# Gate and up weights of a mixture of experts, read as four adjacent rows per partition

### Which function is being tuned?

```python
h = adaln(x, norm2_g, shift2, scale2)            # rmsnorm(x, g) * (1 + scale) + shift
def grouped_moe(h, router_w, router_bias, w_gate, w_up, w_down):
    # 16 experts; a softmax router names one of 4 groups per token, then the top 2 experts in it
    def expert_block(args):
        xb, e = args
        hid = jax.nn.silu(xb @ w_gate[e]) * (xb @ w_up[e])     # (tokens, 2048) @ (2048, 1024)
        return hid @ w_down[e]                                 # (tokens, 1024) @ (1024, 2048)
x = x + gate2 * grouped_moe(h, ...)
```

### Which lines change?

A chunk of gate or up weights is still the same 512 rows, 2 MB in one piece. Before, partition p received rows p, 128 + p, 256 + p and 384 + p as four packets of 4096 B; now it receives rows 4p to 4p + 3, one packet of 16384 B. So tile `kt` of the features is now every fourth feature of 512, from `kt % 4` on. Everything that names expert features follows: `x1` is read with a step of four floats in the gather, the router's transposes and the sums of shift and scale; `router_w` is read as four adjacent rows per partition; and `norm2_g` is brought in as 4 rows of 512 and transposed in four small pieces. The down weights, the number of transfers and the products stay as they are.

```diff
+ADJ = 4
+def feature(kt):
+    first = ADJ * P * (kt // ADJ)
+    return slice(first + kt % ADJ, first + ADJ * P, ADJ)
...
-        NPAR = 116
+        NPAR = 100
...
-            sp.dma_start(mem[100:116, XG:XG + P], norm2_g.rearrange("b (k p) -> (b k) p", p=P)).then_inc(ev("params_in"), 16)
+            sp.dma_start(mem[0:KT // ADJ, XG + 2 * P:XG + (2 + ADJ) * P], norm2_g.rearrange("b (i c) -> (b i) c", c=ADJ * P))\
+              .then_inc(ev("params_in"), 16)
...
                 if j < 8:
-                    w, first, pitch, width = (moe_w_gate, moe_w_up)[j % 2], (j // 2) * 512 * FF, FF, FF
+                    w, first, width, adj = (moe_w_gate, moe_w_up)[j % 2], (j // 2) * 512 * FF, FF, ADJ
                 else:
-                    w, first, pitch, width = moe_w_down, (j - 8) * 2 * P * D, D, D
-                tiles = SLOT // width
-                src = bass.AP(w.tensor, start + first, [[pitch, P], [P * pitch, tiles], [1, width]])
-                dst = at((j % NSLOT) * SLOT, SLOT).rearrange("p (k n) -> p k n", n=width)
+                    w, first, width, adj = moe_w_down, (j - 8) * 2 * P * D, D, 1
+                run = adj * width
+                src = bass.AP(w.tensor, start + first, [[run, P], [P * run, SLOT // run], [1, run]])
+                dst = at((j % NSLOT) * SLOT, SLOT).rearrange("p (k n) -> p k n", n=run)
...
+            nc.scalar.activation(cols[:, c_n2:c_n2 + 16].rearrange("p (i s) -> p s i", s=ADJ),
+                                 bank(6)[:, 2 * P:2 * P + 16].rearrange("p (s i) -> p s i", s=ADJ), ACT.Copy)\
+              .then_inc(ev("n2_ready"), 1)
...
-            act.dma_start(rw, router_w.rearrange("(k p) n -> p k n", p=P)).then_inc(ev("small_in"), 16)
+            act.dma_start(rw.rearrange("p (i s) n -> p i (s n)", s=ADJ), router_w.rearrange("(i p s) n -> p i (s n)", p=P, s=ADJ)).then_inc(ev("small_in"), 16)
...
+            n2 = KT // ADJ
+            for r in range(ADJ):
+                ins = tr(bank(6)[:, 2 * P + r * n2:2 * P + (r + 1) * n2], params_n2[0:n2, r::ADJ], ident[0:n2, 0:n2])
...
-                        ins = mm(bank(7)[:, 16 * (n - 1) + j:16 * (n - 1) + j + 1], a[:, j * P:(j + 1) * P],
+                        ins = mm(bank(7)[:, 16 * (n - 1) + j:16 * (n - 1) + j + 1], a[:, feature(j)],
...
-                                     x1[:, t, kt * P:(kt + 1) * P], ident)
+                                     x1[:, t, feature(kt)], ident)
...
-                        ins = mm(o, x1[:, t, kt * P:(kt + 1) * P],
+                        ins = mm(o, x1[:, t, feature(kt)],
                                  pos1h[:, t, :], start=(t == 0), stop=(t == NT - 1))
```

More of the change, by code:

```diff
@@ L136, in trunk @@
         params = at(XG, P)
+        params_n2 = at(XG + 2 * P, ADJ * P)
         wo_tmp = at(XG, NT, GW)
@@ L643, in _ @@
             tr(bank(6)[:, 0:NPAR], params[0:NPAR, :], ident[0:NPAR, 0:NPAR])
-            tr(bank(6)[:, P:P + 32], params_b[0:32, :], ident[0:32, 0:32]).then_inc(ev("params_T"), 1)
+            tr(bank(6)[:, P:P + 32], params_b[0:32, :], ident[0:32, 0:32])
+            n2 = KT // ADJ
+            for r in range(ADJ):
+                ins = tr(bank(6)[:, 2 * P + r * n2:2 * P + (r + 1) * n2], params_n2[0:n2, r::ADJ], ident[0:n2, 0:n2])
+            ins.then_inc(ev("params_T"), 1)
             def sum_cols(g):
@@ L1356, in _ @@
                     dve.wait_ge(ev("M_summed2"), 1)
+                    dve.wait_ge(ev("n2_ready"), 1)
                     V.scalar_tensor_tensor(a2, bank(7)[:, 16:32], 1.0, cols[:, c_n2:c_n2 + 16], ALU.add, ALU.mult)\
```

### Where does the old version spend its time?

One profiled execution on the slowest core, in us unless ns is written; L12 is line 12 of the kernel. 1 busy time (PEld: TensorE's weight loads), 2 busy tenths in 40 slices (PEclk: granted clock), 3 DMA queues, 4 the chain that ended last, 5 costly groups with the idle time before them and its releaser, 6 DMA issues.

```text
span 1625.6 us, 18101 instructions
## 1 busy us (share of the span) xinstructions
PE 1501.9 (92%) x8030; PEld 925.6 (57%) x8030; DVE 590.8 (36%) x778; ACT 187.8 (12%) x332; POOL 13.9 (1%) x21
## 2 busy tenths in 40 slices
PE   4889999999999999989889989989999999999995
PEld 3667887888445546535435535536484554557533
DVE  5776467876852232122122122122112222111213
ACT  3000332111101211101101101101010110101102
POOL 2000000000000000000000000000000000000000
PEclk9899999999999999999999999999999999999998
DMA  9999686988785599999999999999869999986993
GB/s 335 351 361 388 237 318 244 359 323 349 308 334 186 200 372 409 415 414 410 415 412 410 411 413 404 414 412 405 326 245 395 388 414 414 409 307 259 395 413 143
DMA packets 156608, 573.62 MB, mean 353 GB/s; under 512 B 9782, under 2 KB 44746, under 8 KB 135370
## 3 DMA queue, kind: packets, MB, share of 16 engines
q1 hardware_dynamic: 150952, 566.33, 89.3%
q10 hardware_dynamic: 5540, 5.50, 1.1%
HBM read 569.71 MB, written 2.10 MB: 352 GB/s over the span
## 4 chain that ended last, share of the span: by engine, by line
PE 59%; DMA 23%; SPq 7%; DVE 7%; ACT 2%; issue 1%; DVEq 0%; ACTq 0%
PE ps L987 23%; DMA mem<-in_moe_w_up 21%; PE ps L1011 8%; PE ps L705 7%; PE ps L913 6%; SPq L316 5%; PE ps L936 5%; PE ps L1007 3%; DVE mem L1126 3%; PE ps L958 2%; DVE mem L1108 1%; SPq L322 1%; DMA mem<-in_w_in 1%; DMA mem<-in_w_mod 1%; DVE mem L1160 1%
## 5 line engine op out<-in xcount | busy, mean ns | idle before, releaser
L987 PE MATMUL ps<-mem 128*64 128x512 f32 (+1 forms) x2048 | 523.3, 611 | 49.3 <-DMA mem<-in_moe_w_up 48.9
L987 PEld LDWEIGHTS ps<-mem 128*64 128x64 f32 (+1 forms) x2048 | 179.8, 147 | 359.2 <-issue 353.9
L1108 DVE TENSOR_TENSOR mem<-mem,ps 128x1024 f32<-128x1024 f32 x84 | 98.8, 1205 | 395.1 <-PE ps L958 218.2
L1108 DVE TENSOR_TENSOR mem<-ps,mem 128x512 f32<-128x512 f32 (+6 forms) x105 | 71.1, 717 | 362.6 <-PE ps L1011 205.4
L1011 PE MATMUL ps<-mem 128*64 128x256 f32 x1792 | 198.1, 382 | 1.6 <-issue 1.6
L705 PE MATMUL ps<-mem 128*128 128x256 f32 x896 | 196.5, 380 | 1.8 <-ACT mem L477 1.1
L705 PEld LDWEIGHTS ps<-mem 128*128 128x128 f32 x896 | 169.4, 190 | 26.1 <-ACT mem L477 1.3
L1011 PEld LDWEIGHTS ps<-mem 128*64 128x64 f32 x1792 | 127.9, 138 | 67.4 <-issue 3.5
L1126 DVE SCALAR_TENSOR_TENSOR mem<-mem 128x4096 f32<-128x4096 f32 x32 | 143.4, 4482 | 20.3 <-DMA mem<-in_w_mod 19.4
L936 PEld LDWEIGHTS ps<-mem 128*128 128x128 f32 x1024 | 118.5, 194 | 14.5 <-issue 14.5
L936 PE MATMUL ps<-mem 128*128 128x128 f32 x1024 | 122.4, 279 | 2.9 <-DVE mem L1442 2.9
(11 more groups left out here) (240 smaller groups left out, 685.3 us busy)
## 6 DMA issues: line engine op xcount, KB each, us to landing
mem<-in_moe_w_gate SPq DMA_DIRECT2D x64, 2048.0 KB, 17.3
mem<-in_moe_w_up SPq DMA_DIRECT2D x64, 2048.0 KB, 18.9
mem<-in_moe_w_down SPq DMA_DIRECT2D x64, 2048.0 KB, 20.9
mem<-in_w_mod SPq DMA_DIRECT2D x32, 2048.0 KB, 9.1
mem<-in_w_mod SPq DMA_DIRECT2D x32, 1024.0 KB, 12.7
mem<-in_w_in SPq DMA_DIRECT2D x14, 2048.0 KB, 13.6
mem<-in_w_out SPq DMA_DIRECT2D x8, 2048.0 KB, 13.4
mem<-in_w_in SPq DMA_DIRECT2D x8, 1536.0 KB, 11.4
```

What stands on the lines that cost most here:

```text
L987: ins = mm(o, x0, ws[m][:, kk, hf * 512:(hf + 1) * 512], start=(kt == 0), stop=(kt == KT - 1))
L1108: return V.tensor_tensor(o, a, b, op)
```

### How fast was the old version?

| | before |
|---|---|
| time, median of 3 runs | 1621.4 us (1617.98 to 1625.32) |
| profiled execution: time, span | 1627.35 us, 1625.6 us |
| TensorE (PE) busy | 1501.9 us, 92% |
| TensorE weight loads (PEld) busy | 925.6 us, 57% |
| VectorE (DVE) busy | 590.8 us, 36% |
| DMA, mean over the span | 573.62 MB, 353 GB/s |
| mean granted TensorE clock | 0.969 |

### What happened to the run time?

The edit cost 4.0% of the run time.

The changed kernel takes 1686.5 us (median of 4 runs, 1685.39 to 1688.74) beside 1622.4 us before: a ratio of 1.040, 95% interval 1.0377 to 1.0423. It is 64 us slower.

What follows compares the result with a forecast made beforehand. It took DMA engines and TensorE as two close limits in the expert part, with DMA binding some 813 us. 813 x 2/3 x 3% gave 16 us gain, under 1 us added: 1605 us, range 1592 to 1630.

Steps and rivals of the forecast that it cites:

- the load with a step: Gather and router's transposes load x1 with every fourth float as stationary operand; no such load known in the trace.
- a gain of about 16 us: Expert part: longer gate and up packets, 813 x 2/3 x 3% is 16 us.
- the strongest way to a slower time: Gather's 1024 loads taking twice as long: about 115 us more TensorE, about 1675 us; chance of slower overall 0.21.
- 49.3 us of TensorE waits: TensorE's waits for transfers ahead of the gate and up products, 49.3 us, said to cap the gain.
- idle time take up half: If gather loads double, TensorE's idle time takes up half of the about 115 us added.
- What is added outside the gather: At the kernel's start: four tiny transposes and one copy, under 1 us.
- 3% between 4096 B and 8192 B packets: Inside one expert: down chunks land at 424 GB/s, gate and up at 410 to 412, 3% apart.
- 24 if a packet has a fixed cost: Gate and up transfers: four times fewer packets could give 4 to 5%, or 24 us.
- 20 slices at 388 GB/s or more: Profile's slice line: 20 slices of 40.6 us, some 813 us that the DMA engines bound.
- the mechanism where the transfers bind: Expert part: longer gate and up packets raise the DMA rate in the some 813 us the DMA engines bound.

### Why was the prediction wrong?

**The main cause.** The change reads the token rows with every fourth float as TensorE's stationary operand, and such a load takes twice as long. The gather's 1024 loads and products went from 122.4 to 245.1 us of TensorE. With this step alone put into the old kernel it took 1682.8 us beside 1620.8, 62.0 of the measured 64.1 us. With the step taken out of the gather and the rest of the change kept it took 1610.5 us. The long packets have no part in the doubling: the gather took 245.1 us with 4096 B packets as well as with 16384 B ones, and 123.6 us with long packets and adjacent floats.

**The step that failed.** The prediction let the load with a step cost nothing in its sum, without a row that shows it, forecast a gain of about 16 us (1605 us) with 0.68 for faster and 0.21 for slower, and set the top of its range at 1630 us. It named the doubled load as the strongest way to a slower time, with 1675 us. The runs showed the doubled load: 239 ns a load and product in place of 117. That branch came true, at 1686.5 us. The prediction knew no load with a step in the old kernel's trace, and so no row there gave its price. But a row gave what such a load could cost: the gather's weight loads were busy for 118.5 us beside 122.4 us of products, so they were not hidden behind anything, and any slowing of them would add to TensorE in full. So it came out: with a step of two, three and four floats the gather's loads grew by 6.8, 62.1 and 122.9 us and its products by 6.8, 62.0 and 122.7. With 49.3 us of TensorE waits to pay from, a doubling could not be absorbed. A range that ends at 1630 us left that branch outside.

**The sizes inside that branch.** It priced the gather at 115 us more; it was 122.7. It let idle time take up half, which on 1621.4 us makes 1679 and not the 1675 us it wrote. By the traces of before and after, from the first gather to the end the time rose by 56.0 us (1053.8 to 1109.8): 122.7 more in the gather, less 49.3 of waits for weights that vanished, less 15.8 of gate and up products (523.3 to 507.5 us), while the mean granted clock went from 0.969 to 0.979. These three make 57.6. The other 5.4 us of the 61.4 between the two spans lie ahead of the first gather.

**A term that was left out.** What is added outside the gather was put at under 1 us. The sums of shift and scale were in the diff but not in the sum: their 64 loads have the same step, and each only serves a product of one column, so nothing hides it. They took 14.80 us in place of 8.86. With them, the router's transposes and the small tensors changed alone, the kernel took 1629.8 us beside 1621.4, a ratio of 1.0058 (1.0037 to 1.0079). The sums explain 5.9 of these 8.4 us; the rest was not traced.

**What was right: the packets.** The prediction read 3% between 4096 B and 8192 B packets in windows of one expert and gave 16 us, or 24 if a packet has a fixed cost. (It counted 20 slices at 388 GB/s or more; the line has 21, but one lies ahead of the experts, so its 813 us stand.) With the packets alone changed the kernel took 1601.3 us beside 1621.4, 20 us less, at 425 GB/s in place of 411 between 850 and 950 us. So the size holds, and so does the mechanism where the transfers bind: the waits for weights fell from 49.3 to 35.1 us. The gate and up products were 7.6 us shorter as well (523.3 to 515.7). But they took 518.8 us in the kernel whose packets were short and whose only changes lay ahead of the experts, so 4.5 of the 7.6 us aren't shown to be the packets'. The three parts measured alone sum to 62.0 + 8.4 - 20.1 = 50.3 us, and the whole change cost 64.1. Most of the 20 us is lost because TensorE, with the slow gather, hardly waits for weights any more: with the gather's step and short packets 2.7 us of such waits were left, and adding the long packets took 2.8 us off the stage from the first gather to the end (1112.6 to 1109.8).

**What a step costs.** A load and product of the gather takes 117, 123, 179 and 239 ns at steps of one to four floats. The Trainium skill, page "Advanced Engine Details and Errata", section "SBUF Cachelines", says that SBUF has 16-byte lines, that at least two hits on a line are needed to absorb the access latency, and that a new line with every access costs performance. The gather agrees: two floats of a line read one after the other cost 123 ns, one float of each line 239. The page "SBUF — State Buffer" of the Trainium skill, in the section "Door 1: The DMA port swizzle (why `[64,N]` ≈ `[32,N]`)", adds a free step of four fp32. The measurements contradict that: a step of four floats doubles the load, and two is the largest of these steps that comes nearly free. The page "TensorE: Matmul & The Clock Gate", section "LDWEIGHTS (loading the stationary operand)", of the Trainium skill, puts a load at its columns divided by 1.2, in ns, which makes an estimate of 107 ns for 128 columns. The adjacent load here (117 ns with its product, back to back) is 9% above that, and the one with four floats is twice as long.

### What carries over to other kernels?

When a layout change lengthens DMA packets by interleaving rows, it moves the step somewhere else: list every instruction that now reads with that step, and look first at TensorE's stationary loads of few-column products, whose weight loads fill the line's busy time and so have nothing to hide behind. In float32 a step of two floats was nearly free for such loads and one of three or four was not: two adjacent rows per partition gave 1610.9 us where four gave 1686.5 and the kernel before took 1620.8. Most of the packet gain comes with the first doubling (about 410, 420 and 425 GB/s at 4096, 8192 and 16384 B), and it is worth having only while the transfers bind.

### What did the runs show of the hardware that was not expected?

- The price of a step in the gather's float32 loads is graded, 117, 123, 179 and 239 ns at steps of 4, 8, 12 and 16 bytes, and at four floats the same beside short and long packets (245.1 us for the gather).
- The router's transposes hardly mind the step: a group of eight takes 1.04 us with adjacent floats and 1.11 us with a step of two floats as with one of four. Their weight loads do last longer in the trace, 140 ns (median) before, 209 with a step of two floats and 212 with one of four, so here, other than in the gather, two floats cost as much as four. Each transpose is one instruction where a gather product is two. Why their load doesn't double, and whether the tokens are the operand that it loads, stays open.
- TensorE's granted clock over a stretch of 100 us differs between traces of nearly the same work. Between 850 and 950 us it was 0.97 before and 1.00 with the long packets alone, which would look like an effect of the packets; but with short packets and changes only in what lies ahead of the experts (the sums, the router's transposes and the small tensors) it was 1.00 too, and between 750 and 850 us it was 0.98 before and 0.95 with the long packets. Over 580 to 1560 us it was 0.98 before, 0.99 with the long packets alone, 0.98 with the changes ahead of the experts alone, and 1.00 in the two kernels with the four-float gather, where TensorE was busy for 977 and 980 of the 980 us. What moved it in the single stretches stays open.
